# Attention stage of a decoder trunk: scores in one PSUM bank pair, transposes in two, coefficients per group of row tiles, two units interleaved

## The chip, the cores and the metric

The kernel runs on one core of one Trainium2 chip. The metric is device time in microseconds (us) for one launch. The kernel before takes 2868.73 us, the median of three runs.

## The reference, cut to what matters

The program is a two-layer decoder trunk on 512 tokens of width 1024: an RWKV-7 layer with a dense feed-forward, then a layer of sparse attention with a mixture of experts. The change touches only the attention of the second layer. With 512 tokens, the top 8 blocks of 64 keys are all the blocks there are, so the selected branch and the window branch are both full causal attention, each with keys and values of its own; a third branch attends to 31 compressed keys.

```python
s = jnp.einsum('bgrqd,bgnd->bgrqn', q_c, k_cmp) * scale          # compressed branch
p_cmp = masked_softmax(s, cmp_end[None, :] <= t[:, None])
o_cmp = jnp.einsum('bgrqn,bgnd->bgrqd', p_cmp, v_cmp)
...
s = jnp.einsum('bgrqd,bgqkd->bgrqk', qr_c, k_sel) * scale        # selected branch, causal
p = masked_softmax(s, (key_pos <= t[None, None, :, None])[:, :, None])
o_slc = jnp.einsum('bgrqk,bgqkd->bgrqd', p, v_sel)
...
s = jnp.einsum('bgrqd,bgkd->bgrqk', qr_c, kw) * scale            # window branch, causal
p = masked_softmax(s, wmask)
o_win = jnp.einsum('bgrqk,bgkd->bgrqd', p, vw)
o = g_c[..., 0:1] * o_cmp + g_c[..., 1:2] * o_slc + g_c[..., 2:3] * o_win
```

## The kernel before

The stage is `phase_attend` (lines 1361 to 1668). It works in 16 units, u = 0 to 15: unit u takes head pair f = u // 2 (eight pairs; the pair's two heads are e = 0 and 1) and branch b = u % 2 (selected or window). The 512 queries of a unit are four row tiles m of 128 rows; row tile m sees (m + 1) x 128 keys. They are handled in three groups, `items = [(0, 1), (2,), (3,)]`, here i = 0, 1, 2. Each group goes through these steps, and this document uses the letters on the left:

- S(u,i): `scores` (line 1429, TensorE): queries times keys, 8, 4 and 4 matmuls for i = 0, 1, 2, into a pair of PSUM banks, one bank for each head.
- L(u,i): `lowest` (line 1584, VectorE): reads the scores out of PSUM, subtracts them from the mask into SBUF (`prob`) and takes the row minimum.
- E(u,i): `exps` (line 1526, ScalarE): exponential in SBUF with the row sum.
- C(u): `coefficients` (lines 1593 and 1596, VectorE): reciprocal of the eight row sums of the unit, times the gate. It waits for all eight exponentials of the unit.
- N(u,i): `normalise` (line 1604, VectorE): multiplies the group's probabilities by their coefficient.
- T(u,i): `turn` (line 1448, TensorE): 128x128 transposes of the group, 6, 6 and 8 of them, into a bank pair.
- X(u,i): `evacuate` (line 1543, ScalarE): copies the transposed tiles to SBUF.
- V(u): `values` (line 1460, TensorE): 16 matmuls with the values of the unit into bank 6 or 7.

After every second unit the compressed branch of that head pair is added: CV, `compressed_values` (line 1470, four matmuls), and the pair is stored (line 1549). The compressed branch's probabilities are made twice, each time for four head pairs: CS, `compressed_scores` (line 1480, 64 small matmuls), in unit 0 and unit 5; on VectorE an addition of the mask (1616) and a shift (1622, 1624) in the same unit, and the scaling (1631 to 1644) in the unit after; TC, `turn_compressed` (line 1490, eight transposes), in units 2 and 7.

PSUM is used as three bank pairs. `score_pair, turn_pair = [0, 2, 1], [1, 0, 2]` (line 1400): the scores of group 0, 1, 2 go to pair 0, 2, 1, the transposes of group 0, 1, 2 go to pair 1, 0, 2, so each pair takes scores and transposes in turn. CS and TC use pair 1.

The order of the work is written out by hand, one queue for each engine, in a loop over u (lines 1496 to 1513, 1553 to 1573 and 1652 to 1668):

- TensorE: S(u+1,0), T(u,0), S(u+1,1), T(u,1), [CS, TC], V(u-1), [CV], S(u+1,2), T(u,2)
- VectorE: L(u+1,0), C(u), N(u,0), L(u+1,1), N(u,1), [mask], L(u+1,2), N(u,2), [shift, scaling]
- ScalarE: E(u+1,0), X(u,0), E(u+1,1), X(u,1), E(u+1,2), X(u,2)

The stages before and after it (`phase_compress`, `phase_out_norm`) are separate blocks of instructions; `phase_attend` starts no transfer of its own.

Of the kernel before, what the change touches and what calls it, by code (L numbers as in the profile page):

```python
# [12 lines left out]
ACT = mybir.ActivationFunctionType  # L13
# [3 lines left out]
P = 128  # L17
# [1343 lines left out]
def phase_attend(k):  # L1361
# [48 lines left out]
    with nc.Block() as block:  # L1410
        @block.tensor
        def _(pe):
            def scores(u, i):
                f, b = u // 2, u % 2
                if u == 1:
                    if i < 2:
                        pe.wait_ge(s["lowest"], seen[i])
                    else:
                        pe.wait_ge(s["evac"], moved[0])
                elif u > 1:  # L1420
                    pe.wait_ge(s["evac"], 4 * (u - 2) + moved[i + 1] if i < 2 else 4 * (u - 1) + moved[0])
                if i == 2 and u - 1 in first_at:
                    pe.wait_ge(s["cadd"], 2 * first_at[u - 1] + 2)
                if i == 2 and u - 1 in turn_at:
                    pe.wait_ge(s["cevac"], turn_at[u - 1] + 1)
                for m in items[i]:
                    for e in range(2):
                        rows = slice(64 * e, 64 * e + 64)
                        last = pe.matmul(pair[score_pair[i]][:, e, col[m]:col[m] + width[m]],
                                         qr[rows, f, m * P:(m + 1) * P], keys[b][rows, f // NQ, 0:width[m]],  # L1430
                                         start=True, stop=True)
                        if m == items[i][-1]:
                            last.then_inc(scored[e], 1)

            def turn(u, i):
                pe.wait_ge(s["norm"], 8 * u + seen[i])
                if i and u + 1 < U:
                    pe.wait_ge(s["lowest"], 8 * (u + 1) + seen[i - 1])
                elif i:
                    pe.wait_ge(s["evac"], 4 * (u - 1) + moved[i])  # L1440
                tiles = items[i]
                for e in range(2):
                    for kb in range(tiles[-1] + 1):
                        for m in tiles:
                            if m >= kb:
                                at = kb + m - tiles[0]
                                c = at_p[m] + kb * P
                                last = pe.transpose(pair[turn_pair[i]][:, e, at * P:(at + 1) * P],
                                                    prob[u % 2][e][:, c:c + P], k.c("ident"))
                last.then_inc(s["turn"], 1)  # L1450
# [21 lines left out]

            def compressed_scores(u, a):
                pe.wait_ge(s["evac"], 4 * u + moved[0])
                for m in range(MT):
                    for r in range(NQ):
                        for e in range(2):
                            rows = slice(64 * e, 64 * e + 64)
                            at = (m * NQ + r) * CMPW
                            last = pe.matmul(pair[1][:, e, at:at + CMPW], qn[rows, NQ * a + r, m * P:(m + 1) * P],  # L1480
                                             kc[rows, a, :], start=True, stop=True)
                            if (m, r) == (MT - 1, NQ - 1):
                                last.then_inc(cscored[e], 1)

            def turn_compressed(u, a):
                pe.wait_ge(s["cnorm"], a + 1)
                pe.wait_ge(s["evac"], 4 * u + moved[0])
                for e in range(2):
                    for m in range(MT):
                        last = pe.transpose(pair[1][:, e, m * P:(m + 1) * P],  # L1490
                                            Pc[:, e, NQ * m:NQ * m + NQ, :].rearrange("p b n -> p (b n)"), k.c("ident"))
# [24 lines left out]

        @block.scalar
        def _(act):
# [10 lines left out]
            def evacuate(u, i):  # L1529
                act.wait_ge(s["turn"], 3 * u + i + 1)  # L1530
                if u >= 2:
                    for e in range(2):
                        act.wait_ge(valued[e], u - 1)
                src = pair[turn_pair[i]]
                if i == 0:
# [15 lines left out]
            for i in range(3):  # L1551
                exps(0, i)
            for u in range(U):
                if u - 1 in first_at:
# [4 lines left out]
                evacuate(u, 0)  # L1559
                if u + 1 < U:  # L1560
                    exps(u + 1, 1)
                evacuate(u, 1)
                if u in turn_at:
                    a = turn_at[u]
                    act.wait_ge(s["cturn"], a + 1)
                    for e in range(2):
                        act.wait_ge(cscored[e], a + 1)
                    act.activation(pcT[a], pair[1], ACT.Copy).then_inc(s["cevac"], 1)
                if u + 1 < U:
                    exps(u + 1, 2)  # L1570
                evacuate(u, 2)
                if u >= 3 and u % 2 == 1:
                    store((u - 3) // 2)
# [3 lines left out]
        def _(dve):  # L1577
            def lowest(u, i):
                for m in items[i]:
                    for e in range(2):  # L1580
                        dve.wait_ge(scored[e], 3 * u + i + 1)
                        if u >= 2:
                            dve.wait_ge(s["turn"], 3 * (u - 2) + i + 1)
                        dve.tensor_tensor_reduce(
                            prob[u % 2][e][:, at_p[m]:at_p[m] + width[m]],
                            pair[score_pair[i]][:, e, col[m]:col[m] + width[m]], mask[:, T - width[m]:T], 1.0, 3e38,
                            ALU.add, ALU.min, low[u % 2][:, 4 * e + m:4 * e + m + 1]).then_inc(s["lowest"], 1)

            def coefficients(u):
                f, b = u // 2, u % 2  # L1590
                c = (8 * (f // NQ) + f % NQ) * 3 + 1 + b
                dve.wait_ge(s["exp"], 8 * u + 8)
                dve.reciprocal(coef[u % 2], total[u % 2]).then_inc(s["rec"], 1)
                dve.wait_ge(s["rec"], u + 1)
                both = coef[u % 2].rearrange("p (e m) -> p e m", e=2)
                dve.tensor_tensor(both, both, gates[:, :, c:c + 13:12].rearrange("p m e -> p e m"),
                                  ALU.mult).then_inc(s["coef"], 1)

            def normalise(u, i):
                dve.wait_ge(s["coef"], u + 1)  # L1600
                for m in items[i]:
# [8 lines left out]
            def compressed_add(a):  # L1610
                for e in range(2):
                    dve.wait_ge(cscored[e], a + 1)
                    if a:
                        dve.wait_ge(s["cturn"], a)
                    for_all = cm[:, 0].rearrange("p m (r n) -> p m r n", r=1).to_broadcast([P, MT, NQ, CMPW])
                    dve.tensor_tensor(Pc[:, e].rearrange("p (m r) n -> p m r n", m=MT),
                                      pair[1][:, e, :].rearrange("p (m r n) -> p m r n", m=MT, r=NQ), for_all,
                                      ALU.subtract).then_inc(s["cadd"], 1)
# [33 lines left out]
            for u in range(U):  # L1652
                if u + 1 < U:
                    lowest(u + 1, 0)
                coefficients(u)
                normalise(u, 0)
                if u + 1 < U:
# [4 lines left out]
                if u + 1 < U:  # L1662
                    lowest(u + 1, 2)
                normalise(u, 2)
                if u in first_at:
                    compressed_shift(first_at[u])
# [592 lines left out]
```

## Time and profile before

| | before |
|---|---|
| median of 3 runs | 2868.73 us (2863.46 to 2871.5) |
| profiled execution, device time | 2867.62 us |
| its span | 2865.9 us |
| TensorE busy | 2464.5 us, 86% of the span |
| VectorE busy | 1481.9 us, 52% |
| ScalarE busy | 1158.5 us, 40% |
| mean granted TensorE clock | 0.913 of full |
| attention stage | 1515.9 to 1823.5 us of the span |

A granted clock of 1.0 is 2.4 GHz and 0.5 is 1.2 GHz; a figure between them is a mean over a stretch in which both occurred. A timeline row gives the start, the length from the first instruction's start to the last one's end, the engine, the line and the operation, and in square brackets how long the engine had been idle before it and what ended that. Ends of matmuls are modelled, so a row of matmuls can overlap the start of the next by some 0.07 us.

### The profile page before, as it was taken

The numbers are of one execution on the slowest core, as the hardware profiler recorded it, in microseconds if no ns is written. First come the engines' busy times: TensorE is split into PE (matmuls) and PEld (weight loads), VectorE is DVE, ScalarE is ACT, GpSimd is POOL, SyncE is SP. The second block draws the span as 40 slices with busy tenths as digits, with TensorE's granted clock in tenths as the row PEclk, the third lists the DMA queues.
The fourth block names the chain that finished last, engine by engine and source line by source line (L and its number), as shares of the span: only waits on it lengthen the run. The fifth ranks groups of instructions, "written<-read, shape, count | busy, mean of one in ns | idle before, by whom it ended". The sixth has DMA issues, their size and how long they took to land. (4 is left out here: it accounts for less than half of the span.)

```text
span 2865.9 us, 39038 instructions
## 1 busy us (share of the span) xinstructions
PE 2464.5 (86%) x13225; PEld 1848.0 (64%) x13225; DVE 1481.9 (52%) x2279; ACT 1158.5 (40%) x1717; POOL 272.9 (10%) x280
## 2 busy tenths in 40 slices
PE   8994599999879999979996666857999999999939
PEld 3441499999248888734654333436888988988823
DVE  3005755554443442231134333238898998989942
ACT  5104223222014442101003344107888888888820
POOL 0003533242010000010000000020000000000020
PEclk9995799999799999989996678968999999999969
DMA  3200000000202222231230000019999999999931
GB/s 136 88 29 0 1 0 0 0 0 0 110 30 95 96 99 94 80 123 60 88 118 30 1 1 1 1 38 368 353 369 344 360 350 354 365 346 358 350 132 66
DMA packets 97883, 389.19 MB, mean 136 GB/s; under 512 B 11488, under 2 KB 12000, under 8 KB 93664
## 3 DMA queue, kind: packets, MB, share of 16 engines
q1 hardware_dynamic: 91904, 367.95, 35.1%
q0 software_dynamic: 5920, 20.46, 1.9%
q8 instruction: 36, 0.59, 0.1%
q14 instruction: 23, 0.19, 0.0%
HBM read 374.20 MB, written 12.07 MB: 135 GB/s over the span
## 5 line engine op out<-in xcount | busy, mean ns | idle before, releaser
L2004 DVE TENSOR_TENSOR moe_lo<-moe_raw,moe_hi 128x1024 fp32r<-128x1024 f32 x506 | 605.2, 1221 | 86.3 <-ACT moe_hi L1958 84.3
L1958 ACT ACTIVATE moe_hi<-moe_raw 128x1024 fp32r<-128x1024 f32 x506 | 532.5, 1059 | 126.7 <-PE bank L1949 64.5
L1931 PE MATMUL bank<-moe_hi,moe_gh 128*128 128x256 f32 x1320 | 376.4, 285 | 25.3 <-DVE moe_h L2013 16.1
L1932 PE MATMUL bank<-moe_lo,moe_gh 128*128 128x256 f32 x1320 | 372.0, 282 | 0.0
L1933 PE MATMUL bank<-moe_hi,moe_gl 128*128 128x256 f32 x1320 | 371.7, 282 | 0.0
L1931 PEld LDWEIGHTS bank<-moe_hi,moe_gh 128*128 128x128 f32 x1320 | 249.9, 189 | 31.9 <-DVE moe_h L2013 21.9
L1932 PEld LDWEIGHTS bank<-moe_lo,moe_gh 128*128 128x128 f32 x1320 | 249.9, 189 | 0.6
L1933 PEld LDWEIGHTS bank<-moe_hi,moe_gl 128*128 128x128 f32 x1320 | 250.0, 189 | 0.0
L1000 DVE TENSOR_TENSOR ffn_lo<-ffn_raw,ffn_hi 128x1024 fp32r<-128x1024 f32 x66 | 80.9, 1225 | 205.9 <-ACT ffn_hi L971 205.9
L461 PE MATMUL bank<-slot_a 128*128 128x128 f32 (+1 forms) x1216 | 161.7, 278 | 0.0
L461 PEld LDWEIGHTS bank<-slot_a 128*128 128x128 f32 x1216 | 146.4, 192 | 4.6
L971 ACT ACTIVATE ffn_hi<-ffn_raw 128x1024 fp32r<-128x1024 f32 x66 | 70.0, 1061 | 193.0 <-PE bank L947 103.5
L945 PE MATMUL bank<-ffn_xh,ffn_hi 128*128 128x512 f32 x352 | 137.8, 391 | 8.4 <-DVE ffn_xl L1006 8.4
L946 PE MATMUL bank<-ffn_xh,ffn_lo 128*128 128x512 f32 x352 | 137.4, 390 | 0.0
L947 PE MATMUL bank<-ffn_xl,ffn_hi 128*128 128x512 f32 x352 | 137.4, 390 | 0.0
L867 POOL TENSOR_SCALAR small<-small 128x1 f32<-128x1 f32 x16 | 21.0, 1313 | 1202.8 <-DVE small L851 1202.8
L647 ACT ACTIVATE arena_a<-bank 128x512 f32<-128x512 f32 (+1 forms) x96 | 53.0, 562 | 171.7 <-PE bank L461 171.7
L1234 PE MATMUL bank<-arena_b,slot_b 128*128 128x512 f32 x256 | 110.4, 592 | 1.6 <-PEq L105 1.6
L249 PE MATMUL bank<-arena_a,slot_a 128*128 128x512 f32 x256 | 110.2, 592 | 0.0
L1949 PE MATMUL bank<-moe_hi,moe_th 128*128 128x512 f32 x330 | 105.3, 400 | 0.0
L1949 PE MATMUL bank<-moe_hi,moe_tl 128*128 128x512 f32 x330 | 103.8, 395 | 0.0
L1949 PE MATMUL bank<-moe_lo,moe_th 128*128 128x512 f32 x330 | 103.8, 395 | 0.0
(331 smaller groups left out, 4236.2 us busy)
## 6 DMA issues: line engine op xcount, KB each, us to landing
moe_raw<-in_m_up SPq DMA_DIRECT2D x341, 512.0 KB, 5.9
moe_raw<-in_m_down SPq DMA_DIRECT2D x165, 512.0 KB, 6.4
ffn_raw<-in_w_up SPq DMA_DIRECT2D x44, 512.0 KB, 3.5
slot_a<-in_w_rkv SPq DMA_DIRECT2D x6, 2048.0 KB, 8.0
ffn_raw<-in_w_down SPq DMA_DIRECT2D x22, 512.0 KB, 3.4
rows_y<-moe_y POOLq DMA_DIRECT2D x15, 512.0 KB, 6.9
slot_b<-in_w_kv SPq DMA_DIRECT2D x6, 1024.0 KB, 4.8
slot_a<-in_w_o_a SPq DMA_DIRECT2D x2, 2048.0 KB, 11.0
```

The costliest lines, as they stand in the source:

```text
L249: last = pe.matmul(k.bank[n % 8][0:a.shape[1], :], a, b, start=i == 0, stop=i == len(lhs) - 1)
L461: last = pe.matmul(bank[:, q, 0:width] if width == P else bank[:, q, :], a(q), b(q), start=i == 0, stop=i == len(terms) - 1)
L945: pe.matmul(bank, hi[half][:, w], xh[:, kk, :], start=kk == 0, stop=False)
L946: pe.matmul(bank, lo[half][:, w], xh[:, kk, :], start=False, stop=False)
L947: last = pe.matmul(bank, hi[half][:, w], xl[:, kk, :], start=False, stop=kk == KT - 1)
L1234: last = pe.matmul(bank[:, :], w[:, kk, o * P:(o + 1) * P], XT[:, kk, :], start=kk == 0, stop=kk == KT - 1)
L1931: pe.matmul(out, gh[:, cols], wh[:, w], start=first, stop=False)
L1932: pe.matmul(out, gh[:, cols], wl[:, w], start=False, stop=False)
L1933: last = pe.matmul(out, gl[:, cols], wh[:, w], start=False, stop=end)
L1949: last = pe.matmul(k.bank[2 + i][:, :], a[:, cols], w[u % RING][:, i * 512:(i + 1) * 512], start=x == 0 and a is th and w is hi, stop=x == ...
L1958: act.activation(hi[u % RING][:, :], raw[u % RING][:, :], ACT.Copy).then_inc(s["hi"], 1)
L2004: dve.tensor_tensor(lo[u % RING][:, :], raw[u % RING][:, :], f32(hi[u % RING][:, :]), ALU.subtract).then_inc(s["lo"], 1)
```

## The change

Scores and compressed scores all go to pair 0. Transposes, those of the compressed branch too, go alternately to pairs 1 and 2. Two lists made at build time hold the order in which the scores use pair 0 (`ring`) and in which the transposes use pairs 1 and 2 (`turns`). Each S or CS waits until VectorE has read the entry before it in `ring`; each T or TC waits until ScalarE has copied out the entry two before it in `turns`.

`coefficients` becomes C(u,i): it waits for the exponentials of its own group and works on that group's columns, so that there are three pairs of small instructions for each unit where there was one. The queues become:

- TensorE: ahead of the loop S(0,0), S(0,1), S(0,2), S(1,0); in the loop T(u,0), S(u+1,1), T(u,1), V(u-1), [CV], [TC], S(u+1,2), T(u,2), [CS], S(u+2,0)
- VectorE: C(u,0), N(u,0), L(u+1,0), C(u,1), N(u,1), L(u+1,1), C(u,2), N(u,2), L(u+1,2), [mask, shift, scaling]
- ScalarE: X(u,0), [exponential of the compressed branch], E(u+1,0), X(u,1), [copy of TC], E(u+1,1), X(u,2), E(u+1,2)

```diff
-    score_pair, turn_pair = [0, 2, 1], [1, 0, 2]
+    ring = [(0, 0), (0, 1), (0, 2), (1, 0)]
+    for u in range(U - 1):
+        ring += [(u + 1, 1), (u + 1, 2)]
+        if u in first_at:
+            ring.append(("all", first_at[u]))
+        if u + 2 < U:
+            ring.append((u + 2, 0))
+    older = dict(zip(ring[1:], ring))
+    turns = []
+    for u in range(U):
+        turns += [(u, 0), (u, 1)] + ([("all", turn_at[u])] if u in turn_at else []) + [(u, 2)]
+    place = {key: 1 + n % 2 for n, key in enumerate(turns)}
+    earlier = dict(zip(turns[2:], turns))
...
+            def room(key):
+                if key in older:
+                    u, i = older[key]
+                    if u == "all":
+                        pe.wait_ge(s["cadd"], 2 * i + 2)
+                    else:
+                        pe.wait_ge(s["lowest"], 8 * u + seen[i])
...
+            def emptied(key):
+                if key in earlier:
+                    u, i = earlier[key]
+                    if u == "all":
+                        pe.wait_ge(s["cevac"], i + 1)
+                    else:
+                        pe.wait_ge(s["evac"], 4 * u + moved[i])
...
             for i in range(3):
                 scores(0, i)
+            scores(1, 0)
             for u in range(U):
-                if u + 1 < U:
-                    scores(u + 1, 0)
+                more = u + 1 < U
                 turn(u, 0)
-                if u + 1 < U:
+                if more:
                     scores(u + 1, 1)
                 turn(u, 1)
-                if u in first_at:
-                    compressed_scores(u, first_at[u])
-                if u in turn_at:
-                    turn_compressed(u, turn_at[u])
                 if u:
                     values(u - 1)
                 if u >= 3 and u % 2 == 1:
                     compressed_values((u - 3) // 2)
-                if u + 1 < U:
+                if u in turn_at:
+                    turn_compressed(u, turn_at[u])
+                if more:
                     scores(u + 1, 2)
                 turn(u, 2)
+                if u in first_at:
+                    compressed_scores(first_at[u])
+                if u + 2 < U:
+                    scores(u + 2, 0)
...
-            def coefficients(u):
+            def coefficients(u, i):
...
-                dve.wait_ge(s["exp"], 8 * u + 8)
-                dve.reciprocal(coef[u % 2], total[u % 2]).then_inc(s["rec"], 1)
-                dve.wait_ge(s["rec"], u + 1)
-                both = coef[u % 2].rearrange("p (e m) -> p e m", e=2)
-                dve.tensor_tensor(both, both, gates[:, :, c:c + 13:12].rearrange("p m e -> p e m"),
+                mine = slice(items[i][0], items[i][-1] + 1)
+                both = coef[u % 2].rearrange("p (e m) -> p e m", e=2)[:, :, mine]
+                dve.wait_ge(s["exp"], 8 * u + seen[i])
+                dve.reciprocal(both, total[u % 2].rearrange("p (e m) -> p e m", e=2)[:, :, mine]).then_inc(s["rec"], 1)
+                dve.wait_ge(s["rec"], 3 * u + i + 1)
+                dve.tensor_tensor(both, both, gates[:, mine, c:c + 13:12].rearrange("p m e -> p e m"),
                                   ALU.mult).then_inc(s["coef"], 1)
...
             for u in range(U):
-                if u + 1 < U:
-                    lowest(u + 1, 0)
-                coefficients(u)
-                normalise(u, 0)
-                if u + 1 < U:
-                    lowest(u + 1, 1)
-                normalise(u, 1)
+                for i in range(3):
+                    coefficients(u, i)
+                    normalise(u, i)
+                    if u + 1 < U:
+                        lowest(u + 1, i)
```

## Rows read from the trace of the kernel before

**Rows 1.** The page, busy time of each engine over the span
```profile
PE 2464.5 (86%) x13225; PEld 1848.0 (64%) x13225; DVE 1481.9 (52%) x2279; ACT 1158.5 (40%) x1717; POOL 272.9 (10%) x280
```

**Rows 2.** Busy time by window: window, length, each engine, granted clock, DMA share, GB/s
```profile
1692.00:1797.00 105.00, 64.95 (x325) 32.84 (x325) 37.92 (x156) 45.91 (x123) 0.00 (x0) 0.78 0.00 1
1776.00:1794.00 18.00, 11.30 (x72) 6.30 (x72) 6.32 (x27) 8.80 (x24) 0.00 (x0) 0.96 0.00 0
740.00:760.00 20.00, 17.71 (x18) 4.62 (x18) 13.26 (x20) 0.00 (x0) 0.00 (x0) 0.53 0.01 2
```

**Rows 3.** Waits from 1692 to 1797: who waited for whom, total, times, longest
```profile
PEld bank L1448 <- DVE arena_b L1604: 31.6, 10, 3.6
```

**Rows 4.** Timeline of TensorE, one unit of two, at full clock
```profile
1776.07 1.10 PE L1448 MATMUL bank<-const,arena_b 128*128 128x128 f32 x8 [2.19 <-DVE arena_b L1604]
1777.10 0.93 PE L1429 MATMUL bank<-arena_b 64*128 64x128 f32 x8
1780.67 0.88 PE L1448 MATMUL bank<-const,slot_b 128*128 128x128 f32 x6 [2.65 <-DVE slot_b L1604]
1781.48 0.92 PE L1429 MATMUL bank<-arena_b 64*128 64x384 f32 x4
1784.19 0.87 PE L1448 MATMUL bank<-const,slot_b 128*128 128x128 f32 x6 [1.79 <-DVE slot_b L1604]
1784.99 2.38 PE L1460 MATMUL bank<-arena_b 128*64 128x512 f32 x16
...
1788.30 1.13 PE L1429 MATMUL bank<-arena_b 64*128 64x512 f32 x4
```

**Rows 5.** Timeline of VectorE: L2, N2, L0, C, N0, L1, N1
```profile
1702.79 0.69 DVE L1584 CUSTOM_DVE_ANT_0 slot_b<-bank,arena_b 128x512 f32<-128x512 f32 x1 [6.01 <-PE bank L1429]
...
1704.02 0.88 DVE L1604 TENSOR_SCALAR arena_b<-arena_b 128x512 f32<-128x512 f32 x2
1706.93 0.29 DVE L1584 CUSTOM_DVE_ANT_0 arena_b<-bank,arena_b 128x128 f32<-128x128 f32 x1 [2.03 <-PE bank L1429]
...
1708.05 0.20 DVE L1593 RECIPROCAL arena_b<-arena_b 128x8 f32<-128x8 f32 x1
...
1708.49 1.01 DVE L1604 TENSOR_SCALAR slot_b<-slot_b,arena_b 128x128 f32<-128x128 f32 x4
1711.78 0.56 DVE L1584 CUSTOM_DVE_ANT_0 arena_b<-bank,arena_b 128x384 f32<-128x384 f32 x1 [2.29 <-PE bank L1429]
...
1712.74 0.75 DVE L1604 TENSOR_SCALAR slot_b<-slot_b,arena_b 128x384 f32<-128x384 f32 x2
```

**Rows 6.** Timeline of ScalarE: one exponential of group 2, the copy of group 2
```profile
1704.25 0.71 ACT L1526 ACTIVATE slot_b<-slot_b,arena_b 128x512 f32<-128x512 f32 x1
...
1706.08 1.02 ACT L1543 ACTIVATE arena_b<-bank 128x1024 f32<-128x1024 f32 x1 [1.03 <-PE bank L1448]
```

**Rows 7.** Timeline of TensorE: first scores, T(8,0), T(14,0), the last step
```profile
1515.96 4.77 PE L1429 MATMUL bank<-arena_b 64*128 64x128 f32 x24 [2.13 <-PEq L1294]
...
1691.92 1.54 PE L1448 MATMUL bank<-const,arena_b 128*128 128x128 f32 x6 [2.65 <-DVE arena_b L1604]
...
1796.96 1.54 PE L1448 MATMUL bank<-const,arena_b 128*128 128x128 f32 x6 [2.65 <-DVE arena_b L1604]
...
1821.29 1.07 PE L1470 MATMUL bank<-arena_b 32*64 32x512 f32 x4
```

**Rows 8.** Timeline of TensorE: first compressed scores; values behind the second
```profile
1530.37 7.04 PE L1480 MATMUL bank<-arena_b 64*128 64x32 f32 x64
...
1637.61 4.53 PE L1460 MATMUL bank<-arena_b 128*64 128x512 f32 x16
```

**Rows 9.** Timeline of VectorE: compressed branch, mask, first and last of the scaling
```profile
1537.44 1.29 DVE L1616 TENSOR_TENSOR arena_b<-bank,arena_b 128x512 f32<-128x512 f32 x2 [8.60 <-PE bank L1480]
...
1561.48 1.28 DVE L1631 TENSOR_TENSOR arena_b<-arena_b 128x512 f32<-128x512 f32 x2
...
1564.95 1.23 DVE L1644 TENSOR_TENSOR arena_b<-arena_b 128x1024 f32<-128x1024 f32 x1
```

More of the change, by code:

```diff
@@ L1412, in _ @@
         def _(pe):
+            def room(key):
[5 more added lines that the diff above has]
+                        pe.wait_ge(s["lowest"], 8 * u + seen[i])
             def scores(u, i):
                 f, b = u // 2, u % 2
[L1415 to L1425, printed above, removed]
+                room((u, i))
                 for m in items[i]:
@@ L1428, in scores @@
                         rows = slice(64 * e, 64 * e + 64)
-                        last = pe.matmul(pair[score_pair[i]][:, e, col[m]:col[m] + width[m]],
+                        last = pe.matmul(pair[0][:, e, col[m]:col[m] + width[m]],
                                          qr[rows, f, m * P:(m + 1) * P], keys[b][rows, f // NQ, 0:width[m]],
@@ L1447, in turn @@
                                 c = at_p[m] + kb * P
-                                last = pe.transpose(pair[turn_pair[i]][:, e, at * P:(at + 1) * P],
+                                last = pe.transpose(pair[place[u, i]][:, e, at * P:(at + 1) * P],
                                                     prob[u % 2][e][:, c:c + P], k.c("ident"))
@@ L1471, in compressed_values, with compressed_scores @@
                               pcT[a][32 * r:32 * r + 32, e, :], start=False, stop=True).then_inc(cvalued[e], 1)
-            def compressed_scores(u, a):
-                pe.wait_ge(s["evac"], 4 * u + moved[0])
+            def compressed_scores(a):
+                room(("all", a))
                 for m in range(MT):
@@ L1479, in compressed_scores @@
                             at = (m * NQ + r) * CMPW
-                            last = pe.matmul(pair[1][:, e, at:at + CMPW], qn[rows, NQ * a + r, m * P:(m + 1) * P],
+                            last = pe.matmul(pair[0][:, e, at:at + CMPW], qn[rows, NQ * a + r, m * P:(m + 1) * P],
                                              kc[rows, a, :], start=True, stop=True)
@@ L1486, in turn_compressed @@
                 pe.wait_ge(s["cnorm"], a + 1)
-                pe.wait_ge(s["evac"], 4 * u + moved[0])
+                emptied(("all", a))
                 for e in range(2):
                     for m in range(MT):
-                        last = pe.transpose(pair[1][:, e, m * P:(m + 1) * P],
+                        last = pe.transpose(pair[place["all", a]][:, e, m * P:(m + 1) * P],
                                             Pc[:, e, NQ * m:NQ * m + NQ, :].rearrange("p b n -> p (b n)"), k.c("ident"))
@@ L1533, in evacuate @@
                         act.wait_ge(valued[e], u - 1)
-                src = pair[turn_pair[i]]
+                src = pair[place[u, i]]
                 if i == 0:
@@ L1553, in _ @@
             for u in range(U):
+                more = u + 1 < U
+                evacuate(u, 0)
                 if u - 1 in first_at:
@@ L1556, in _ @@
                     act.activation(Pc, Pc, ACT.Exp, scale=-1.0).then_inc(s["cexp"], 1)
-                if u + 1 < U:
+                if more:
                     exps(u + 1, 0)
-                evacuate(u, 0)
-                if u + 1 < U:
-                    exps(u + 1, 1)
                 evacuate(u, 1)
@@ L1567, in _ @@
                         act.wait_ge(cscored[e], a + 1)
-                    act.activation(pcT[a], pair[1], ACT.Copy).then_inc(s["cevac"], 1)
-                if u + 1 < U:
+                    act.activation(pcT[a], pair[place["all", a]], ACT.Copy).then_inc(s["cevac"], 1)
+                if more:
+                    exps(u + 1, 1)
+                evacuate(u, 2)
+                if more:
                     exps(u + 1, 2)
-                evacuate(u, 2)
                 if u >= 3 and u % 2 == 1:
@@ L1616, in compressed_add @@
                     dve.tensor_tensor(Pc[:, e].rearrange("p (m r) n -> p m r n", m=MT),
[L1617 removed]
+                                      pair[0][:, e, :].rearrange("p (m r n) -> p m r n", m=MT, r=NQ), for_all,
                                       ALU.subtract).then_inc(s["cadd"], 1)
```

15 lines of the change are left out of this document (3 added, 12 removed).

## The prediction

> **What bounds the kernel now.** I read the page first: TensorE is busy for 86% of the span [rows 1], so whatever shortens a stage must shorten TensorE's part of it. Then the busy time by window over six units of the attention stage, from T(8,0) to T(14,0): TensorE is busy for 64.95 of 105 us there, VectorE for 37.92 and ScalarE for 45.91, and the mean granted clock is 0.78 [rows 2]. No engine is full. Then the waits of that stretch: TensorE's weight loads wait for N (line 1604) [rows 3]. The timeline says how. In one unit there are three idle stretches of TensorE, 2.65, 1.79 and 2.19 us, each ended by N [rows 4], and each of VectorE's L steps starts after an idle stretch ended by the scores [rows 5]. The order explains it. L(u+1,i) stands ahead of N(u,i) on VectorE, so N(u,i) is held until S(u+1,i) is computed and read, although its own data has long been there; T(u,i) waits for that N, and the next S stands behind T. So TensorE and VectorE take turns. The stage is bound by the sum of the two: per unit TensorE 64.95/6 = 10.8 us and the three gaps, 6.6 us, make 17.4; the marks T(8,0) at 1691.92 and T(14,0) at 1796.96 [rows 7] give 105.04/6 = 17.51.
>
> **The steps' prices, at full clock.** From one start to the next: T0 0.81, S1 about 0.85 (0.92 with its end), T1 0.80, V 2.30, S2 1.06 (1.13), T2 1.03, S0 0.86 (0.93) [rows 4]; CV 1.0 in every second unit [rows 7]. TensorE's sum is 7.7, and 8.2 with half a CV. VectorE [rows 5]: L0 from 1706.93 to the reciprocal at 1708.05 and 0.08 more, 1.20; C, from the reciprocal to N0, 0.44; N0 1.01, N1 0.75, N2 0.88; L1 1.04 (1711.78 to 1712.74 and 0.08), L2 1.31 (1702.79 to 1704.02 and 0.08). A hand-over between the engines takes 0.03 to 0.05 us.
>
> **Part 1, the order.** N(u,i) now stands ahead of L(u+1,i), and S(u+1,0) is computed a unit earlier. I set time 0 at the end of L(u,2) and follow the queues. VectorE: C0 to 0.44, N0 to 1.45, L0 to 2.65 (S0 has run from 0.05 to 0.98). TensorE: T0 starts at 1.50, S1 at 2.70, when L0 has left pair 0, and ends at 3.62. VectorE: C1, N1 to 3.84, L1 to 4.88. TensorE: T1 at 3.89, V at 4.70, S2 at 7.00 to 8.13, T2 at 8.06. VectorE: C2 and N2 end at 6.20, hidden by V; L2 from 8.16 to 9.47. A unit without CV takes 9.5, with CV 10.5, on average 10.0 us, of which TensorE idles 1.7 in four gaps of at most 0.5. Six units: 105.0 before, 60.0 after, **45.0 less**. What ends last is then the ring S, L, S through pair 0 at groups 0 and 1 and behind L2, and V, S2 in between.
>
> **Part 2, the single score pair.** It is in that chain: S1 waits for L0 (idle 0.4) and the next S0 for L2 (0.4); S2 waits for nothing, as V lies in front of it. Here the Trainium skill's "Perfetto Trace Analysis", section Matmuls, speaks against the change: independent matmul groups should rotate through different PSUM banks, so that the read-out of one overlaps the next. The kernel before does rotate, and its trace still shows the three gaps [rows 4], so here the row does not bear the rule out; what it would cost is the second rival.
>
> **Part 3, coefficients per group.** Two more pairs per unit. The one pair in the trace takes 0.44 for eight columns; the new ones work on four or two, not shown, between nothing and 0.44 each, and I take 0.44, as the start and the wait between the two instructions stay. C1 is on the chain, C2 lies beside V and would cost 0.44 without it. A gain of up to 0.1 us each from the fewer columns makes 3 us over the stage at most.
>
> **Part 4, two pairs for transposes, and ScalarE.** T waits for the copy two before it. T(u,0) waits for X(u-1,1), T1 for X(u-1,2), T2 for X(u,0). The tightest is T1 at 3.89: X(u-1,2) follows T(u-1,2), which ended 0.3 before time 0, and takes 1.02 [rows 6], so it has 3 us to spare. E(u,2) follows it, two tiles of 0.71 and a reading of the sum, so it ends near 2.3; C2 asks for it at 4.88. ScalarE's sum is 45.91/6 = 7.7 of 10.0 us per unit [rows 2]. Nothing there is late.
>
> **Part 5, the head and the units with compressed work.** Before, from the first scores at 1515.96 to T(8,0) at 1691.92 takes 175.96 us [rows 7]. After:
> - Head: four S steps, 4.77 measured as one run [rows 7], now with L0, L1, L2 exposed between them (3.55), then C and N0 (1.45) and hand-overs: 9.9.
> - Unit 0: T0, S1, T1, S2 at the lower clock (1.9 times, as V 4.53 against 2.38 [rows 4, 8]) 6.7, L2 1.3, CS 7.04 [rows 8], mask 1.29 [rows 9], shift, two instructions on 1024 columns like the 1.23 one [rows 9], 2.5, C and N0 1.5, hand-overs 0.3: 20.6. CS now stands ahead of S(2,0), and mask and shift ahead of C(1,0), with nothing beside them.
> - Unit 1: 9.5, the scaling 4.7 (1561.48 to 1566.18 [rows 9]), 2.9 for steps at the lower clock: 17.1. The scaling stays ahead of the next unit's first step, as before.
> - Unit 2: 9.5, TC 1.0, 2.5 for the clock behind the scaling's gap: 13.0. Unit 3: 10.5. Unit 4: 9.5.
> - Unit 5: 10.5, CS about 6.5, mask 1.3, shift 2.5: 20.7 (rounded). Unit 6: 9.5 + 4.7 + 1.4 = 15.6. Unit 7: 10.5 + 1.0 + 1.9 = 13.4.
>
> The sum is 130.3, **45.7 less**.
>
> **Part 6, the end.** Before, T(14,0) at 1796.96 to the end of the last step, 1822.36, is 25.4 us [rows 7]. After: unit 14 takes 9.5, then T0, where T1 waits for C1 and N1 (1.19), T1 0.80, V 2.30, CV 1.0, T2 1.10, its copy 1.1, V 2.38, CV 1.07, together 10.9: 20.4, **5.0 less**. The next stage waits for this stage's end and for no transfer started in it, so all of it reaches the end of the kernel.
>
> **The sum.** 45.0 + 45.7 + 5.0 = 95.7 us less, if the plain units stay at 2.4 GHz. The clock is the open size. At the shown 63% busy with gaps of 1.8 to 2.7 us a unit had a clock of 0.96, but the mean of six is 0.78 [rows 2]; TensorE would now be busy for 83% with gaps of at most 0.5. I allow 5 us, three units with T0, S1 and T1 at the lower level (1.7 us each on the chain). The profiled execution took 2867.62 us: 2867.6 - 95.7 + 5 = 2776.9, and 2778 against the median, which lies 1.1 above it.
>
> **Rivals.**
> - *Clock as before.* If the lower level keeps its share (44% of the time at a clock of 0.78): all steps at the lower level make a unit of 15.5 (S0 1.8, T0, S1 and T1 4.7, V and half a CV 5.5, S2 2.0, L2 1.3, hand-overs), so 44% adds 2.4 us in each of about 12 units, 29 us, in the place of the 5 allowed: 2802. For it speaks that from 740 to 760 TensorE was busy for 17.7 of 20 us and had 0.53 [rows 2]; against it, those are other matmuls, and the attention's own unit had 0.96. *All at the lower level*: 5.5 x 12 = 66 us, again in the place of the 5: 2839.
> - *The banks.* If none of L runs beside T or V, a unit costs 8.2 + 3.55 for L + 0.44 and 0.75 for C1 and N1 or half of these, 12.4 us: 2.4 more in 15 units, 36 us: 2814. Against it: only S needs pair 0, and T and V, half of TensorE's work, do not. The rule of the Trainium skill on rotating banks (Part 3) describes this case; by it the change would give up some 36 of the 91 us.
> - *Slower.* ScalarE has X ahead of E, and C(u,i) waits for E(u,i) with L(u+1,i), and so the next S, behind it. If E comes late in every group, the engines take turns as now and the two more coefficient pairs are added: 17.5 + 0.9 us, 15 units, 13 us: 2882. It begins when ScalarE is over 2.6 us late (4.88 - 2.3), and turns the sign when the wait is over 10 us per unit. ScalarE's 7.7 of 10.0 us speaks against it.
> - *No effect.* The old turns stay because T's waits bind where L's did: 2869. The spare 3 us speaks against it.
>
> **Chances.** Forecast (2764 to 2795) 0.62; clock as before 0.20; banks 0.07; all low 0.05; no effect 0.03; slower 0.03. The range runs from 2764 (3 us from the small instructions, 5 for the clock, 6 for the early units at full clock) to 2820, which takes in the clock as before and the banks. 0.3% is about what a measurement of this kernel can tell from no change: faster 0.94, same 0.03, slower 0.03.
>
> **What would show it.** In a plain unit: T0 to T0 of 9.5 to 10.5 us; gaps of TensorE ahead of T0, S1, T1 and S0 of 0.35 to 0.5, none ahead of S2 and T2; N0 ended before T0 and no longer after an L; a clock over 0.95 from 8 to 14; CS behind T2, followed by a gap for mask and shift. A unit over 12 us at full clock makes the chain wrong, a clock under 0.85 the size, and a VectorE idle ended by line 1526 makes ScalarE the bound.

## The result, and the profile after

The changed kernel takes 2761.88 us, the median of four runs (2758.87 to 2762.22), against 2870.11 us for the kernel before in its runs: the ratio is 0.962, with a 95% interval of 0.9596 to 0.9645. That is 108 us less where I forecast 91, and the time lies 2 us under the low end of my range. The profiled execution took 2762.22 us, 105.4 less than the one before.

The changed kernel's busy time by window: the whole stage, from the first scores to the last CV, and the six units from T(8,0) to T(14,0), as in [rows 2].

```profile
1515.34:1715.09 199.75, 162.31 (x1008) 88.61 (x1008) 125.96 (x506) 119.31 (x332) 0.00 (x0) 0.87 0.00 1
1635.66:1693.51 57.85, 50.88 (x324) 26.48 (x324) 40.72 (x181) 42.69 (x125) 0.00 (x0) 1.00 0.00 1
```

The whole stage of the kernel before, in the same view:

```profile
1515.96:1822.36 306.40, 197.99 (x1008) 110.57 (x1008) 117.42 (x442) 126.38 (x332) 0.00 (x0) 0.73 0.00 1
```

The stage is 306.40 - 199.75 = 106.65 us shorter, so the change is all there. TensorE executes the same 1008 matmuls. It idles for 37.4 us in place of 108.4, 71 less, and it is busy for 162.3 us in place of 198.0, 36 less, with the granted clock up from 0.73 to 0.87. Two thirds of the gain are idle time, one third is the same work at a higher clock. In the six plain units (those without compressed scores, scaling or TC) the mean clock is 1.00.

The timeline of TensorE in the changed kernel, a unit without CV (T0, S1, T1, V, S2, T2, S0 and the next T0), is to be read beside [rows 4]:

```profile
1635.66 0.87 PE L1464 MATMUL bank<-const,arena_b 128*128 128x128 f32 x6 [0.41 <-DVE arena_b L1624]
1636.77 0.92 PE L1440 MATMUL bank<-arena_b 64*128 64x384 f32 x4 [0.23 <-DVE arena_b L1603]
1637.83 0.87 PE L1464 MATMUL bank<-const,arena_b 128*128 128x128 f32 x6
1638.63 2.37 PE L1476 MATMUL bank<-arena_b 128*64 128x512 f32 x16
1640.94 1.13 PE L1440 MATMUL bank<-arena_b 64*128 64x512 f32 x4
1642.00 1.09 PE L1464 MATMUL bank<-const,arena_b 128*128 128x128 f32 x8
1643.46 0.93 PE L1440 MATMUL bank<-arena_b 64*128 64x128 f32 x8 [0.37 <-DVE arena_b L1603]
1644.80 0.88 PE L1464 MATMUL bank<-const,slot_b 128*128 128x128 f32 x6 [0.41 <-DVE slot_b L1624]
```

The three gaps of 2.65, 1.79 and 2.19 us have become three of 0.41, 0.23 and 0.37; I had forecast a fourth, ahead of T1. The view gives T1 (the third row) no idle time, because S1 ends only 0.1 us before N1 does, and yet it is N1 that T1 waits for: in the unit of the next view S1 ends at 1571.78, N1 starts at 1571.12 and takes 0.75, and T1 starts at 1571.92. VectorE's timeline in that plain unit, from C0 on (the reciprocal of C0, N0, the first and last step of L0, the reciprocal of C1, N1, the first step of L1), is to be read beside [rows 5]:

```profile
1568.28 0.17 DVE L1614 RECIPROCAL arena_b<-arena_b 128x4 f32<-128x4 f32 x1
...
1568.69 1.01 DVE L1624 TENSOR_SCALAR slot_b<-slot_b,arena_b 128x128 f32<-128x128 f32 x4
1569.62 0.28 DVE L1603 CUSTOM_DVE_ANT_0 arena_b<-bank,arena_b 128x128 f32<-128x128 f32 x1
...
1570.38 0.42 DVE L1603 CUSTOM_DVE_ANT_0 arena_b<-bank,arena_b 128x256 f32<-128x256 f32 x1
1570.72 0.16 DVE L1614 RECIPROCAL arena_b<-arena_b 128x2 f32<-128x2 f32 x1
...
1571.12 0.75 DVE L1624 TENSOR_SCALAR slot_b<-slot_b,arena_b 128x384 f32<-128x384 f32 x2
1571.81 0.56 DVE L1603 CUSTOM_DVE_ANT_0 arena_b<-bank,arena_b 128x384 f32<-128x384 f32 x1
```

From C0 to L1 VectorE has no idle time. It starts one step some 0.08 us before the row of the last one ends: the row of N0 has 1.01 us, but L0 starts 0.93 after the start of N0. So a row of steps is to be summed by their starts. And a pair of small instructions takes 0.40 us from its start to the start of N.

The table puts the terms of my sum beside what the marks of T(u,0) in the two profiles give, in us.

| stretch | before | forecast | after |
|---|---|---|---|
| first scores to T(0,0) | 8.0 | 9.9 | 10.8 |
| unit 0 (CS, mask, shift) | 25.3 | 20.6 | 16.2 |
| unit 1 (scaling) | 19.4 | 17.1 | 15.0 |
| unit 2 (TC) | 18.9 | 13.0 | 12.4 |
| units 3 and 4 | 39.4 | 20.0 | 19.3 |
| unit 5 (CS, mask, shift) | 25.7 | 20.7 | 18.4 |
| units 6 and 7 (scaling, TC) | 39.2 | 29.0 | 28.3 |
| units 8 to 13 | 105.0 | 60.0 | 57.9 |
| T(14,0) to the end | 25.4 | 20.4 | 21.6 |
| allowance for the clock | | 5.0 | |
| sum | 306.4 | 215.7 | 199.8 |

### The profile page after: what moved, and what is told of

The parts are those of the page before. It is cut to its first block and busy times, and to the rows that moved or that the text cites. A ratio compares the mean times of both kernels' runs of the same rounds, so it can differ in the third digit from the quotient of the medians.

```text
span 2760.6 us, 39112 instructions
## 1 busy us (share of the span) xinstructions
PE 2428.1 (88%) x13225; PEld 1826.3 (66%) x13225; DVE 1491.3 (54%) x2343; ACT 1151.2 (42%) x1717; POOL 274.3 (10%) x280
## 5 line engine op out<-in xcount | busy, mean ns | idle before, releaser
L1963 PE MATMUL bank<-moe_hi,moe_th 128*128 128x512 f32 x330 | 105.4, 400 | 0.0
```

Of the source, the lines that this page charges most:

```text
L1963: last = pe.matmul(k.bank[2 + i][:, :], a[:, cols], w[u % RING][:, i * 512:(i + 1) * 512], start=x == 0 and a is th and w is hi, stop=x == ...
```

## The experiments

What lies outside the stage took 2558.8 to 2562.6 us in the profiled executions of the kernels in this table (device time less stage), so medians that are a few us apart can mislead. I give the median and its ratio, and compare the stage's length in the profiled execution, which is free of that, but is one execution. By the ratios alone e3, e5 and e9 can't be told from the changed kernel, as their intervals overlap with its own; what is said of them rests on the timelines.

| kernel | median us | ratio to before (95%) | stage us | clock in the stage |
|---|---|---|---|---|
| before | 2866.8 to 2871.2 | | 306.4 | 0.73 |
| changed | 2761.9 | 0.962 (0.9596 to 0.9645) | 199.8 | 0.87 |
| e1, coefficients per unit | 2803.9 | 0.977 (0.9735 to 0.9799) | 243.2 | 0.78 |
| e2, old order | 2899.1 | 1.011 (1.0071 to 1.0138) | 335.9 | 0.67 |
| e3, old pairs | 2754.8 | 0.960 (0.9567 to 0.9629) | 195.5 | 0.89 |
| e4, before, gaps filled | 2829.7 | 0.986 (0.9828 to 0.9892) | 270.6 | 0.91 |
| e5, coefficients early | 2755.8 | 0.961 (0.9591 to 0.963) | 195.7 | 0.88 |
| e6, compressed work beside V | 2738.2 | 0.955 (0.9528 to 0.9565) | 181.4 | 0.92 |
| e8, both, three pairs | 2735.2 | 0.954 (0.9521 to 0.9563) | 169.2 | 0.95 |
| e9, changed, gaps filled | 2753.1 | 0.960 (0.9578 to 0.9623) | 192.6 | 0.93 |

The theory: the order in VectorE's queue made the gain, by setting N free of the next unit's scores; the clock followed from the shorter gaps; the pairs of banks had little to do with it. The rival: the gain comes from the pairs, scores and transposes being apart.

**e2, the order undone alone.** The three queues are those of the kernel before, with the new pairs and the coefficients per group; VectorE's loop shows it.

```diff
             for u in range(U):
-                for i in range(3):
-                    coefficients(u, i)
-                    normalise(u, i)
-                    if u + 1 < U:
-                        lowest(u + 1, i)
+                if u + 1 < U:
+                    lowest(u + 1, 0)
+                coefficients(u, 0)
+                normalise(u, 0)
+                if u + 1 < U:
+                    lowest(u + 1, 1)
+                coefficients(u, 1)
+                normalise(u, 1)
...
```

> New bank pairs and coefficients per group, but all three queues in the order of the kernel before (L(u+1,i) ahead of C and N(u,i), and S(u+1,0) in its old place). Order theory: TensorE and VectorE take turns again, 6.6 us of gaps per unit and two more pairs of small instructions in them (2 x 0.37 us), 17.5 + 0.7 us per unit: 2870 to 2885 us. Bank theory (the gain comes from the pairs for transposes being apart from the pair for scores): most of the gain stays, under 2800 us.

Measured 2899.1 us, the stage 335.9: all of the gain gone, and 29 us more than in the kernel before. TensorE's timeline shows the gaps back, T0 and T1 of unit 14 and T2 behind V:

```profile
1823.32 1.54 PE L1459 MATMUL bank<-const,arena_b 128*128 128x128 f32 x6 [2.62 <-DVE arena_b L1616]
1824.79 1.65 PE L1443 MATMUL bank<-arena_b 64*128 64x384 f32 x4
1828.63 1.54 PE L1459 MATMUL bank<-const,arena_b 128*128 128x128 f32 x6 [2.19 <-DVE arena_b L1616]
...
1837.01 1.09 PE L1459 MATMUL bank<-const,arena_b 128*128 128x128 f32 x8 [2.59 <-DVE arena_b L1616]
```

They are 2.62, 2.19 and 2.59 us, where the kernel before had 2.65, 1.79 and 2.19: the two added pairs of small instructions, 0.40 each, stand in the second and third. The head is longer too, 13.6 us from the first scores to T(0,0) in place of 8.0, as with the single score pair its S steps wait for L (see e3). Over the stage TensorE idles for 12.6 us more (335.94 less 214.9, against 108.4), and the remaining 17 are its busy time, 214.9 us against 198.0, at a clock of 0.67 against 0.73; that part I had not expected, and the time came out 14 us above my upper figure. The new pairs with the old order gain nothing, so the theory of the banks is out.

**e3, the pairs undone alone.** The new queues, with the pairs of the kernel before; a list at build time gives each user of a pair the one before it to wait for.

```diff
...
-    place = {key: 1 + n % 2 for n, key in enumerate(turns)}
...
+    at_pair = {key: 1 if key[1] == "all" else ([0, 2, 1] if key[0] == "S" else [1, 0, 2])[key[2]] for key in users}
...
+    for key in users:
+        before_in_pair[key] = latest.get(at_pair[key])
+        latest[at_pair[key]] = key
...
```

> The changed kernel with its new queues, but each group's scores and transposes in the pairs that they had in the kernel before (scores 0, 2, 1; transposes 1, 0, 2; compressed branch in 1), each user waiting for the one before it in its pair. My prediction had S1 and the next S0 wait for L in the chain (0.4 us each). Chain theory as I now read the trace: VectorE's row C0, N0, L0, C1, N1 sets T0 and T1 whatever S waits for, so S0 and S1 start earlier and the unit stays at 9.64 us: within 2 us of the changed kernel, 2760 to 2764. Rival, the single pair's waits are on the chain: 0.4 to 0.8 us less per unit, 2750 to 2756. Rival, the one pair shared with transposes costs: over 2770.

Measured 2754.8 us; the stage is 195.5, 4.2 less than in the changed kernel. The expectation allowed 2 us for the chain theory, and by the time alone the rival (0.4 to 0.8 us per unit) would have it. The timeline says otherwise: the plain units take 9.14 and 10.15 us, as in the changed kernel. The 4 us lie ahead of T(0,0), which starts 6.8 us after the first scores and in the changed kernel 10.8. Here the four first S steps run as one row of 4.78 us, and T(0,0) then waits for N0. In the changed kernel each of S(0,1), S(0,2) and S(1,0) waits for L, 3.90 us in all, and the four rows sum to 6.93 us, at a granted clock of 0.50 but for the first (0.56). The first row is one of these in the changed kernel, the others are e3's:

```profile
1518.26 1.65 PE L1440 MATMUL bank<-arena_b 64*128 64x384 f32 x4 [1.37 <-DVE arena_b L1603]
...
1514.52 4.78 PE L1440 MATMUL bank<-arena_b 64*128 64x128 f32 x24 [2.13 <-PEq L1294]
1521.34 1.32 PE L1456 MATMUL bank<-const,arena_b 128*128 128x128 f32 x6 [2.05 <-DVE arena_b L1616]
...
1639.84 0.87 PE L1456 MATMUL bank<-const,slot_b 128*128 128x128 f32 x6 [0.85 <-DVE slot_b L1616]
1640.65 0.92 PE L1440 MATMUL bank<-arena_b 64*128 64x384 f32 x4
1642.01 0.88 PE L1456 MATMUL bank<-const,slot_b 128*128 128x128 f32 x6 [0.45 <-DVE slot_b L1616]
```

In e3's plain units S0 and S1 wait for nothing, and the idle time, 0.85 ahead of T0 and 0.45 ahead of T1, is ended by N. T1 starts 2.17 us after T0 in both kernels. In the plain units the wait for pair 0 was only standing in front of the wait for N.

**e1, the coefficients per unit.** One pair of small instructions at the start of a unit, as before.

```diff
...
-                dve.wait_ge(s["exp"], 8 * u + seen[i])
-                dve.reciprocal(both, total[u % 2].rearrange("p (e m) -> p e m", e=2)[:, :, mine]).then_inc(s["rec"], 1)
+                dve.wait_ge(s["exp"], 8 * u + 8)
+                dve.reciprocal(coef[u % 2], total[u % 2]).then_inc(s["rec"], 1)
...
-                    coefficients(u, i)
+                    if i == 0:
+                        coefficients(u)
```

> The changed kernel, but with the coefficients made once per unit, for all eight row sums, ahead of N(u,0), as in the kernel before. Chain theory: C(u) must wait for the last exponential E(u,2), which in the changed kernel ends 2.16 us after L(u,2); VectorE stalls there with N and L behind it, and one pair of small instructions (0.37 us) leaves the chain, so a plain unit goes from 9.64 to about 11.4 us on average: 15 x 1.8 = 27 us, 2789 us, and up to 2815 if the longer gap of TensorE, near 2.9 us, drops its clock. Rival, the three pairs are a cost and nothing waits for E: 2 x 0.37 us less on VectorE, 2756 us or no difference.

Measured 2803.9 us, the stage 43.4 us longer than in the changed kernel: without the coefficients per group the new order gains 63 of the 107 us (306.4 to 243.2). VectorE's timeline shows the stall for the last exponential, and TensorE's the gap that it leaves, with T0, S1 and T1 at the lower clock behind it:

```profile
1663.00 0.20 DVE L1612 RECIPROCAL arena_b<-arena_b 128x8 f32<-128x8 f32 x1 [2.17 <-ACT slot_b L1544]
```

```profile
1650.75 1.54 PE L1464 MATMUL bank<-const,arena_b 128*128 128x128 f32 x6 [2.72 <-DVE arena_b L1623]
1652.22 1.65 PE L1440 MATMUL bank<-arena_b 64*128 64x384 f32 x4
1653.80 1.54 PE L1464 MATMUL bank<-const,arena_b 128*128 128x128 f32 x6
```

The stall, 2.17 us, is as expected (2.16). Over the stage TensorE idles for 60.3 us (243.15 less 182.81), 23 more than in the changed kernel, and is busy for 20.5 us more, at a clock of 0.78:

```profile
1516.70:1759.85 243.15, 182.81 (x1008) 99.05 (x1008) 117.34 (x442) 121.07 (x332) 0.00 (x0) 0.78 0.00 1
```

**e4, the kernel before with its gaps filled.** It measures what the clock alone is worth. The gaps get transposes of the identity, which the group's own then overwrite; they start as soon as the pair is free, and so the wait for N moves behind them.

```diff
-                pe.wait_ge(s["norm"], 8 * u + seen[i])
+                if i == 0:
+                    pe.wait_ge(s["lowest"], 8 * u + 8)
+                    if u:
+                        pe.wait_ge(s["evac"], 4 * (u - 1) + moved[0])
...
+                for n in range([8, 5, 6][i]):
+                    pe.transpose(pair[turn_pair[i]][:, 0, 0:P], k.c("ident"), k.c("ident"))
+                pe.wait_ge(s["norm"], 8 * u + seen[i])
```

> The kernel before, with 8, 5 and 6 transposes of the identity added in TensorE's three gaps of each unit, into the pair that the group's own transposes then overwrite; nothing of the computation is changed. It asks how much of the gain is the clock alone. Clock theory: with the gaps filled TensorE stays at 2.4 GHz, and a unit is its full-clock work of 8.2 us and the same gaps of 6.6 us, 14.9 in place of 17.5: about 36 us less over the stage, 2834 us. Rival, the lower clock does not come from the gaps: no change, 2870, or some us more where the added work ends after N.

Measured 2829.7 us; the stage is 35.8 us shorter than before, as expected, though TensorE does 304 more transposes. In its plain units the clock is the full one (T0 with its remaining gap, behind S1 the five fillers, T1):

```profile
1595.03 0.88 PE L1454 MATMUL bank<-const,arena_b 128*128 128x128 f32 x6 [1.62 <-DVE arena_b L1610]
...
1596.68 0.76 PE L1445 MATMUL bank<-const 128*128 128x128 f32 x5
1598.55 0.88 PE L1454 MATMUL bank<-const,arena_b 128*128 128x128 f32 x6 [1.10 <-DVE arena_b L1610]
...
1613.89 4.09 PE L1486 MATMUL bank<-arena_b 64*128 64x32 f32 x64
```

A plain unit takes 14.5 or 15.5 us. The last row is the second CS, here in the old queue and the old pair: 4.09 us, where the kernel before took 6.34 for it and 7.04 for the first [rows 8], with a granted clock of 0.50 during the first:

```profile
1530.40:1537.40 7.00, 7.00 (x65) 6.88 (x64) 0.00 (x0) 0.81 (x1) 0.00 (x0) 0.50 0.00 0
...
1631.34 6.34 PE L1480 MATMUL bank<-arena_b 64*128 64x32 f32 x64
```

So the price of CS that I took was that of the lower clock.

**e9, the changed kernel with its long gaps filled.** 8 transposes behind mask and shift, 30 behind the scaling.

```diff
+                emptied((u, i))
+                if i == 0:
+                    for n in range(8 if u - 1 in first_at else 30 if u - 2 in first_at else 0):
+                        pe.transpose(pair[place[u, i]][:, 0, 0:P], k.c("ident"), k.c("ident"))
                 pe.wait_ge(s["norm"], 8 * u + seen[i])
-                emptied((u, i))
```

> The changed kernel, with 8 transposes of the identity added in TensorE's gap behind mask and shift (units 1 and 6) and 30 in the gap behind the scaling (units 2 and 7); nothing of the computation is changed. It parts a gap from the clock it leaves behind. Clock theory: T0, S1, T1 and V of units 2 and 7, and some of units 1 and 6, run at 2.4 GHz; those cost 1.9 to 2.7 us per unit more than in the plain units: 6 to 8 us less, 2754 to 2756 us. Rival, the clock follows something else: 2762 us or more.

Measured 2753.1 us, the stage 7.1 us shorter than in the changed kernel. The timeline around T(2,0), in the changed kernel first (T0, S1, V) and then here (the fillers, T0, S1):

```profile
1557.37 1.54 PE L1464 MATMUL bank<-const,arena_b 128*128 128x128 f32 x6 [5.03 <-DVE arena_b L1624]
1558.84 1.65 PE L1440 MATMUL bank<-arena_b 64*128 64x384 f32 x4
...
1561.90 3.04 PE L1476 MATMUL bank<-arena_b 128*64 128x512 f32 x16
```

```profile
1551.37 3.49 PE L1458 MATMUL bank<-const 128*128 128x128 f32 x30
1556.47 0.88 PE L1467 MATMUL bank<-const,arena_b 128*128 128x128 f32 x6 [1.61 <-DVE arena_b L1627]
1557.57 0.92 PE L1440 MATMUL bank<-arena_b 64*128 64x384 f32 x4 [0.23 <-DVE arena_b L1606]
```

N comes no earlier: 30 fillers and 1.61 us of idle time now stand where the gap of 5.03 was. The steps behind it are shorter. Unit 2 goes from 12.4 to 10.3 us, unit 7 from 13.3 to 11.3, and units 1 and 6 lose 1.2 and 1.1; the plain units, which have no fillers, take 0.06 us more, with the two waits in the other order.

**e5 and e6, what is left on the chain.** e5 computes the coefficients of the next unit's groups 0 and 1 where VectorE is idle beside V.

```diff
-                    coefficients(u, i)
+                    if u == 0 or i == 2:
+                        coefficients(u, i)
                     normalise(u, i)
+                    if i == 2 and u + 1 < U:
+                        for early in range(2):
+                            coefficients(u + 1, early)
```

> The changed kernel with C(u+1,0) and C(u+1,1) moved from the start of unit u+1 to the place behind N(u,2), ahead of L(u+1,2), where VectorE is idle beside V. Chain theory (VectorE's row C0, N0, L0, C1, N1 sets T0 and T1): both pairs of small instructions, 0.37 us each, leave the chain, and only S0 and S1 take back a little; a plain unit goes from 9.14 to about 8.5 us (from 10.15 to 9.5 with CV), 0.65 us in each of 14 units: 9 us, 2753 us. Rival, the score pair's waits set T0 and T1 (as in Part 2 of my prediction): under 0.2 us per unit, 2760 us.

Measured 2755.8 us; the plain unit goes from 9.14 to 8.69 and from 10.15 to 9.70, 0.45 less and not 0.65. Both theories have a part of it: with the small instructions gone, S1 waits for L0 and T1 follows S1, so the score pair binds now. The stage is 4.1 us shorter, less than the 6.3 of 14 units, as units 0 to 2 are longer (17.5 us for unit 0 in place of 16.2).

```profile
1673.50 0.93 PE L1440 MATMUL bank<-arena_b 64*128 64x128 f32 x8 [0.37 <-DVE arena_b L1603]
1674.42 0.87 PE L1464 MATMUL bank<-const,arena_b 128*128 128x128 f32 x6
1675.80 0.92 PE L1440 MATMUL bank<-arena_b 64*128 64x384 f32 x4 [0.50 <-DVE arena_b L1603]
1676.65 0.88 PE L1464 MATMUL bank<-const,arena_b 128*128 128x128 f32 x6
```

e6 moves the compressed branch's work beside V; CS takes its new place in `ring` too, and the scaling is cut in two behind its sum (`compressed_scale_rest` is the second part).

```diff
                 turn(u, 1)
+                if u in first_at:
+                    compressed_scores(first_at[u])
                 if u:
                     values(u - 1)
...
+                    if i == 2 and u in first_at:
+                        compressed_add(first_at[u])
+                        compressed_shift(first_at[u])
                     if u + 1 < U:
                         lowest(u + 1, i)
-                if u in first_at:
-                    compressed_add(first_at[u])
-                    compressed_shift(first_at[u])
-                if u - 1 in first_at:
-                    compressed_scale(first_at[u - 1])
+                    if i == 1 and u - 1 in first_at:
+                        compressed_scale(first_at[u - 1])
+                    if i == 1 and u - 2 in first_at:
+                        compressed_scale_rest(first_at[u - 2])
```

> The changed kernel with the compressed branch's work moved beside V: CS ahead of V(u-1), mask and shift ahead of L(u+1,2), the scaling cut in two, one part behind L(u+1,1) of the next unit and the rest there in the unit after. Chain theory: the gaps of TensorE of 2.19 and 5.03 us in units 0, 1, 5 and 6 go, and with them the lower clock behind them (T0, S1, T1 and V of units 1, 2, 6 and 7). Unit 1 and 6 lose 5 us each, unit 5 3.5, unit 0 1.5, units 2 and 7 2 each: 19 us, 2743 us. Rival, the work is only moved on the same chain: no difference.

Measured 2738.2 us, the stage 18.4 us shorter than in the changed kernel. Units 1 and 6 lose 5.4 and 5.6 us. Unit 5 loses only 1.1, since the clock fell within CS there and V and CV ran at the lower one, though no gap preceded them:

```profile
1584.61 4.42 PE L1497 MATMUL bank<-arena_b 64*128 64x32 f32 x64
1588.96 4.53 PE L1477 MATMUL bank<-arena_b 128*64 128x512 f32 x16
1593.42 1.51 PE L1487 MATMUL bank<-arena_b 32*64 32x512 f32 x4
```

**e8, both moves, with three pairs in turn.**

```diff
...
+    at_pair = {key: ([0, 2, 1] if key[0] == "S" else [1, 0, 2])[key[2]] for key in users if key[1] != "all"}
+    at_pair.update({key: 1 if key[0] == "S" else 2 for key in users if key[1] == "all"})
...
```

> The two moves together (C(u+1,0) and C(u+1,1) early; compressed work beside V), and each group's scores and transposes in the pairs of the kernel before, TC in pair 2. If the gains add: 9 + 19 + 7 (what the old pairs gave the changed kernel) and 1 for S1 no longer waiting for L0: 36 us, 2726 us, faster than every kernel so far. If the single-pair gain of the head is lost again because VectorE is then the bound there: 2733 us.

Measured 2735.2 us, ratio 0.954 (0.9521 to 0.9563), under the changed kernel's 0.962. That is 9 us above the 2726 that I expected if the gains added, and 2 above the other figure. Its stage of 169.2 us, 30.6 less than in the changed kernel, is the shortest; the medians are 27 us apart. The plain unit takes 8.69 or 9.33 us. With CV that is 0.37 less than in e5, the wait of S1 for L0 that three pairs take away. Without CV it is the same as in e5: there VectorE's reciprocal of C(u+1,1) now waits 1.51 us for ScalarE's exponentials (at 1653.92) and holds L2 behind it. By the intervals e8 can't be told from e6 (0.9528 to 0.9565). The stage is 12.2 us shorter in the profiled executions, but e6's is the slowest of its four (2742.5 against 2737.7 to 2738.4) and e8's the fastest of its own (2731.7); the medians differ by 3 us, and whether e8 is ahead stays open.

## Why the prediction was right and wrong

- **What bounds the kernel** was read rightly: e2 puts the turns of the two engines back, and with them the whole time.
- **Part 1**, the unit of 9.5 or 10.5 us, was 9.14 or 10.15. The term is VectorE's row: I summed each step to the end of its row, and the next one starts some 0.08 before that, three times on the chain (N0, L0 and L2); a small pair is 0.40 and not 0.44, twice. That makes 0.3 us per unit, and 2.1 us in units 8 to 13.
- **Part 2 failed as a step.** I put S1's wait for L0 and S0's for L2 on the chain. In the plain units they were not (e3: same unit, three pairs); they cost 4 us once, ahead of T(0,0), in part as waits and in part as a lower clock. The Trainium skill, "Perfetto Trace Analysis", section Matmuls, says that independent groups of matmuls should rotate through different PSUM banks. The traces agree at that place, where nothing else lies between the scores, and in e5, where the row of VectorE was short enough for the pair to bind (0.37 us in e8's units with CV); in the changed kernel's plain units rotating gives nothing. The second rival, by which one pair would cost 36 us, did not come true. (It names Part 3 for the rule, which stands in Part 2.)
- **Part 3** was right in direction: C1 is on the chain, C2 is not. e5 shows that C0 and C1 are worth 0.45 us per unit. e1 shows what I had not priced, that without this part VectorE would stall for the last exponential and the stage would be 43 us longer.
- **Part 4** was right: E(u,2) ends 2.17 us into the unit (e1's stall), where I had 2.3, and VectorE waits for no exponential in the changed kernel's plain units.
- **Part 5 is the step that failed, and most of the miss lies there**: 130.3 us forecast, 120.3 measured. I priced CS at 7.04 and 6.5 us and unit 0's steps at the lower clock. CS took 4.25 and 4.35, in the rows below, and T1, S2 and T2 of unit 0 ran at full clock. Units 0 and 5 make 6.7 of the 10 us; unit 1 makes 2.1, as V and a part of T1 ran at full clock there too. The head went the other way, 10.8 us for 9.9: I had taken the four S steps at the 4.77 of their unbroken row, and apart they took 6.93. What sets the price of CS is the clock: it takes 4.09 us in the old order with the gaps filled (e4), and 3.76 at a granted clock of 1.00 (e8, last row below), where [rows 8] had 7.04 at 0.50. I carried a clock over with a duration.

```profile
1529.15 0.88 PE L1464 MATMUL bank<-const,arena_b 128*128 128x128 f32 x6
1530.35 1.13 PE L1440 MATMUL bank<-arena_b 64*128 64x512 f32 x4 [0.32 <-DVE arena_b L1603]
1531.55 1.10 PE L1464 MATMUL bank<-const,arena_b 128*128 128x128 f32 x8
...
1532.88 4.25 PE L1496 MATMUL bank<-arena_b 64*128 64x32 f32 x64 [0.23 <-DVE arena_b L1603]
...
1597.84 4.35 PE L1496 MATMUL bank<-arena_b 64*128 64x32 f32 x64 [0.37 <-DVE arena_b L1603]
...
1578.50 3.76 PE L1489 MATMUL bank<-arena_b 64*128 64x32 f32 x64
```

- **Part 6** was 1.2 us short: the last V took 4.06 us in place of 2.38, at a granted clock of 0.57. It stands behind an idle 1.11 us, as it did in the kernel before, where it took 2.38; why it differs stays open.

```profile
1710.03 4.06 PE L1476 MATMUL bank<-arena_b 128*64 128x512 f32 x16 [1.11 <-ACT arena_b L1561]
```

- **The allowance of 5 us** for a lower clock in plain units was not needed: from unit 8 to 13 the mean clock was 1.00, and units 3 and 4 took 19.3 us for 20.0. It is the second largest part of the miss. The terms add up: 10.0 + 2.1 + 5.0 - 1.2 = 15.9 us, and 215.7 - 199.8 = 15.9. The low end of the range, 2764, allowed 6 us for the early units where 10 were there.
- **The rivals.** The clock did not stay as before: 0.87 in the stage and 1.00 in plain units. Nothing of the slower rival was seen.

## What to carry to other kernels

Where two engines take turns, look in the queue of the one in the middle for a step whose data is long there and that stands behind a step that waits; swapping the two was worth more here than any bank assignment (63 us of the stage, in e1, and 107 with the coefficients cut to the same groups as well). A wait that ends an idle stretch is not yet on the chain: another may end at the same moment behind it, as N behind L here, and only taking the first away shows it. A duration of TensorE is to be carried over with its clock: sum a stage at both levels and let the range take in both. In the units whose gaps closed here the higher one came true; in CS it was now one, now the other.

## What the runs showed of the hardware that I had not expected

The clock made a third of the gain. With the same work in the same order, e4 gets 35.8 of 306.4 us back by keeping TensorE at work for a part of each gap of 1.8 to 2.7 us (1.62, 1.10 and 1.39 us of them stay idle), and the mean clock in the stage goes from 0.73 to 0.91. The clock makes small losses larger: in e2 TensorE idles for 12.6 us more than in the kernel before, and its busy time grew by 17 us, more than the idle time itself.

And an idle gap is not needed for a fall. In e6's unit 5 the last gap that the timeline shows ahead of CS is 0.23 us, ahead of S1, and CS, 64 matmuls of 32 columns, begins at a granted clock of 1.00; it is 0.76 from 1587 to 1588 and 0.50 from 1588 on, with TensorE busy all along, and V behind it takes 4.53 us. CS of unit 0 in the changed kernel goes the same way: 1.00 at its start, 0.50 from 1536 on. In e8, in the same place as in e6, CS stays at 1.00 and V takes 2.38, and in e1, e3 and e5 the CS of unit 5 takes 3.76 too. Why they differ stays open. It may also be why e6's profiled execution is its slowest: its mean clock is 0.934, and 0.936 or 0.937 in the other three.
